# Loading and starting a hybrid encoder's input projection with four panels at once, and moving one PSUM copy to the front of its step

**Profiler page.** One profiled execution on the slowest core, in us unless ns is written; L12 is line 12 of the kernel. 1 busy time (PEld: TensorE's weight loads), 2 busy tenths in 40 slices (PEclk: granted clock), 3 DMA queues, 4 the chain that ended last, 5 costly groups with the idle time before them and its releaser, 6 DMA issues.

```text
span 391.4 us, 6344 instructions; the slowest of 8 cores (387.9 to 391.4 us)
## 1 busy us (share of the span) xinstructions
PE 377.0 (96%) x2546; PEld 370.9 (95%) x2546; DVE 226.1 (58%) x331; ACT 182.4 (47%) x298; POOL 74.4 (19%) x101
## 2 busy tenths in 40 slices
PE   6999989999999999999999999999999999999990
PEld 2999989999999999999999999999999999999980
DVE  2778861458794698776756756656655344244203
ACT  3867782729673377455334244243252433233200
POOL 0237477203000042111211211112112000000000
PEclk9999989999999999999999999999999999999996
DMA  7999967828434334556443443444545355351004
GB/s 218 314 336 340 307 215 247 293 99 279 136 120 128 108 118 134 178 170 207 159 147 127 163 160 114 157 162 135 151 152 159 113 161 162 107 162 54 2 0 135
DMA packets 18893, 64.86 MB, mean 166 GB/s; under 512 B 2224, under 2 KB 2992, under 8 KB 18736
## 3 DMA queue, kind: packets, MB, share of 16 engines
q1 hardware_dynamic: 18288, 63.39, 50.8%
q10 hardware_dynamic: 432, 0.68, 0.6%
q0 software_dynamic: 144, 0.39, 0.3%
HBM read 63.14 MB, written 1.32 MB: 165 GB/s over the span
## 4 chain that ended last, share of the span: by engine, by line
PE 84%; DMA 9%; DVE 2%; ACT 1%; issue 1%; SPq 0%; POOL 0%; DVEq 0%; POOLq 0%; ACTq 0%
PE bank L151 25%; PE bank L152 25%; PE bank L153 25%; PE bank L1138 8%; DMA x_raw_sb<-x_tiles 7%; DMA w_raw_sb<-w_in_panels 2%; DVE w_lo_sb L778 1%; ACT w_hi_sb L574 1%; DVE residual_sb L1049 1%; PE bank L1146 1%; PE bank L1101 0%; ACT square_junk_sb L582 0%; SPq L408 0%; PE bank L1316 0%; SPq L422 0%
## 5 line engine op out<-in xcount | busy, mean ns | idle before, releaser
L778 DVE TENSOR_TENSOR w_lo_sb<-w_raw_sb,w_hi_sb 128x1024 fp32r<-128x1024 f32 (+2 forms) x90 | 121.9, 1371 | 63.4 <-ACT w_hi_sb L574 63.4
L151 PE MATMUL bank<-v_hi_sb,w_hi_sb 128*128 128x322 f32 x352 | 109.8, 312 | 0.0
L153 PE MATMUL bank<-v_hi_sb,w_lo_sb 128*128 128x322 f32 x352 | 109.6, 311 | 0.0
L152 PE MATMUL bank<-v_lo_sb,w_hi_sb 128*128 128x322 f32 x352 | 109.5, 311 | 0.0
L574 ACT ACTIVATE w_hi_sb<-w_raw_sb 128x1024 fp32r<-128x1024 f32 (+2 forms) x90 | 90.6, 1025 | 1.4 <-DMA w_raw_sb<-w_in_panels 1.3
L152 PEld LDWEIGHTS bank<-v_lo_sb,w_hi_sb 128*128 128x128 f32 x352 | 66.5, 189 | 0.1
L153 PEld LDWEIGHTS bank<-v_hi_sb,w_lo_sb 128*128 128x128 f32 x352 | 66.5, 189 | 0.0
L151 PEld LDWEIGHTS bank<-v_hi_sb,w_hi_sb 128*128 128x128 f32 x352 | 66.3, 188 | 0.1
L151 PE MATMUL bank<-act_hi_sb,w_hi_sb 128*128 128x322 f32 x176 | 54.8, 311 | 0.0
L152 PE MATMUL bank<-act_lo_sb,w_hi_sb 128*128 128x322 f32 x176 | 54.7, 311 | 0.0
L153 PE MATMUL bank<-act_hi_sb,w_lo_sb 128*128 128x322 f32 x176 | 54.7, 311 | 0.0
(11 more groups left out here) (135 smaller groups left out, 478.6 us busy)
## 6 DMA issues: line engine op xcount, KB each, us to landing
w_raw_sb<-w_gu_panels SPq DMA_DIRECT2D x44, 512.0 KB, 3.3
w_raw_sb<-w_down_blocks SPq DMA_DIRECT2D x22, 512.0 KB, 4.2
x_raw_sb<-x_tiles SPq DMA_DIRECT2D x20, 512.0 KB, 8.3
w_raw_sb<-w_in_panels SPq DMA_DIRECT2D x12, 512.0 KB, 11.6
w_raw_sb<-w_out_panels SPq DMA_DIRECT2D x5, 512.0 KB, 5.2
own_tokens_sb<-own SPq DMA_DIRECT2D x4, 400.0 KB, 8.7
residual_sb<-residual SPq DMA_DIRECT2D x1, 1288.0 KB, 9.5
w_raw_sb<-w_out_panels SPq DMA_DIRECT2D x3, 384.0 KB, 6.3
```

The costliest lines, as they stand in the source:

```text
L151: pe.matmul(out, w[0], x[0], start=first, stop=False, skip_group_check=True)
L152: pe.matmul(out, w[0], x[1], start=False, stop=False, skip_group_check=True)
L153: return pe.matmul(out, w[1], x[0], start=False, stop=last, skip_group_check=True)
L778: dve.tensor_tensor(w_lo[:, slot(u), 0:n], w_raw[:, u % RAW, 0:n], w_hi[:, slot(u), 0:n].bitcast(F32), ALU.subtract).then_inc(w_lo_made, 1)
```

**Old kernel.**

- median time of 3 runs: 395.83 us (394.76 to 410.19)
- profiled execution: 393.24 us, span of its slowest core (core 0) 391.4 us, of the others 387.9 to 390.9 us
- busy on core 0: TensorE 377.0 us (96%), VectorE 226.1 us (58%), ScalarE 182.4 us (47%), GpSimd 74.4 us (19%)
- DMA, first six of 40 slices: 218, 314, 336, 340, 307, 215 GB/s

**Reference program.**

```python
def _layer(h, norm1_g, w_in, ...):
    u = _rmsnorm(h, norm1_g)
    z = u @ w_in                      # 1024 -> 3*384 + 384 + 256
    xa, gb, gc = ...                  # short convolution, 384 each
    a = gb * _short_conv(gc * xa, conv_w)
    p = _multiscale_pool(xp, pool_w, pool_scale)
    f = _fourier(xf)                  # FFT over all tokens and over 64 features
    mix = jnp.concatenate([_rms(a), _rms(p), _rms(f)], axis=-1) * mix_g
    h = h + mix @ w_out
    v = _rmsnorm(h, norm2_g)
    gate, up = split(v @ w_gate_up)   # 2816 each
    return h + (jax.nn.silu(gate) * up) @ w_down
```

**Patch.** The first four panels run together over k. The host lays out their weights as four whole units, unit i holding k = 2i and 2i + 1 of all four; each is loaded next to the own blocks of the same two k, and ScalarE and VectorE work in the same order, one pair of k at a time, with the squares of the pair in between. The sum of squares for the first norm comes ahead of the head's last k instead of behind panel 3. Tile 0 follows the head directly, tiles 1 and 2 follow panel 4. The load of constant columns is split in two, some later loads change places, and 20 instead of 22 matmuls on zeros run at the start. From step 7 on, ScalarE does the copy of the sample sums first, then all table scales, the first square, the weight splits, and the other squares.

```diff
@@ -78,7 +78,7 @@
 WINDOWS_AT = (2, 5, 7)
 HIGH_AT = (5, 8)
 LOADED_TO = (7, 8, 9, 10, 11, 12, 13, 14, 15, 17, 18, 19, 20)
-SPLIT_FIRST = 3
+FIRST = 4
 SPLIT_TO = (4, 5, 5, 6, 7, 8, 9, 10, 12, 13, 14, 15)
 LAST = PANELS - 1
 PW_UNIT = LAST
@@ -111,7 +111,7 @@
 XRAW, XTAB = 7, 5
 GU_BANKS = 6
 GU_AHEAD, GU_LAG = 5, 3
-WARM = 22
+WARM = 20
 
 
 N_IN, N_POOL, N_CONV, N_FOUR, N_MLP, N_END = range(6)
@@ -272,7 +272,7 @@
 
         cols_landed, ones_landed, resid_landed = sem("cols_landed"), sem("ones_landed"), sem("resid_landed")
         own_landed = [sem(f"own_landed{i}") for i in range(4)]
-        counts_landed = sem("counts_landed")
+        counts_landed, icnt_landed = sem("counts_landed"), sem("icnt_landed")
         rconst_landed, table_landed = sem("rconst_landed"), [sem(f"table_landed{i}") for i in range(len(TABLE_PIECES))]
         w_landed = [sem(f"w_landed{i}") for i in range(RAW)]
         w_first_hi_made, w_first_lo_made = sem("w_first_hi_made"), sem("w_first_lo_made")
@@ -421,23 +421,20 @@
                 def load_own(i):
                     sp.dma_start(xT[:, 2 * i:2 * i + 2, :], c["own"][i, :, :, :]).then_inc(own_landed[i], 16)
 
-                load_unit(0)
-                load_own(0)
-                load_own(1)
-                load_unit(1)
-                load_own(2)
-                load_own(3)
-                load_unit(2)
-                load_unit(3)
+                for i in range(FIRST):
+                    load_unit(i)
+                    load_own(i)
+                sp.dma_start(cols[:, COL_ONES:COL_ICNT], c["columns"][:, COL_ONES:COL_ICNT]).then_inc(ones_landed, 16)
                 load_tile(0)
                 load_table(0)
-                sp.dma_start(cols[:, COL_ONES:COL_N], c["columns"][:, COL_ONES:COL_N]).then_inc(ones_landed, 16)
                 load_unit(4)
                 load_tile(1)
+                load_unit(5)
+                load_tile(2)
                 sp.dma_start(counts[:, :, :, :], c["counts"]).then_inc(counts_landed, 16)
-                for t in range(2, META_TILE):
-                    load_unit(3 + t)
-                    load_tile(t)
+                sp.dma_start(cols[:, COL_ICNT:COL_N], c["columns"][:, COL_ICNT:COL_N]).then_inc(icnt_landed, 16)
+                load_unit(6)
+                load_tile(3)
                 load_tile(META_TILE)
                 load_table(1)
                 for s in range(PANELS):
@@ -445,8 +442,8 @@
                         load_tile(t)
                     for u in range(LOADED_TO[s], LOADED_TO[s + 1]):
                         load_unit(u)
-                    if s in (2, 5):
-                        load_table(2 + s // 5)
+                    if s in (2, 7):
+                        load_table(2 + s // 7)
 
                 for t in TILES_LOADED[PANELS]:
                     load_tile(t)
@@ -527,8 +524,8 @@
                 pool.tensor_tensor(ssum[:, :], ssum[:, :], sq_in(3), ALU.add).then_inc(sq_added, 4)
                 for t in range(3):
                     rms(t)
-                pool.wait_ge(ones_landed, 16)
                 pool.wait_ge(counts_landed, 16)
+                pool.wait_ge(icnt_landed, 16)
                 for s in range(PANELS):
                     if s == PANELS - 4:
 
@@ -622,23 +619,30 @@
                 act.activation(w_hi[:, 0, 0:D // 2], w_raw[:, 0, 0:D // 2], ACT.Copy).then_inc(w_first_hi_made, 1)
                 act.activation(w_hi[:, 0, D // 2:D], w_raw[:, 0, D // 2:D], ACT.Copy).then_inc(w_hi_made, 1)
                 act.wait_ge(cols_landed, 16)
-                for k in range(KD):
-                    if k == KD // 2:
-                        split_units(1)
-                    if k % 2 == 0:
-                        act.wait_ge(own_landed[k // 2], 16)
-                    act.activation(xT_hi[:, k, :], xT[:, k, :], ACT.Copy, scale=col(COL_G1, k)).then_inc(own_hi_made, 1)
-                split_units(2)
-                for k in range(KD):
-                    act.activation(sq_in(k), xT[:, k, :], ACT.Square).then_inc(sq_made, 1)
-                    if k == KD // 2 - 1:
-                        split_units(SPLIT_FIRST)
+                for i in range(FIRST):
+                    act.wait_ge(own_landed[i], 16)
+                    for k in (2 * i, 2 * i + 1):
+                        act.activation(xT_hi[:, k, :], xT[:, k, :], ACT.Copy, scale=col(COL_G1, k)).then_inc(own_hi_made, 1)
+                    act.activation(sq_in(2 * i), xT[:, 2 * i, :], ACT.Square).then_inc(sq_made, 1)
+                    if i + 1 < FIRST:
+                        split_units(i + 1)
+                    act.activation(sq_in(2 * i + 1), xT[:, 2 * i + 1, :], ACT.Square).then_inc(sq_made, 1)
 
                 def tiles(ts):
+
+                    for t in ts:
+                        scales([t])
+                        squares([t])
+
+                def scales(ts):
 
                     for t in ts:
                         if t > 2 and t != META_TILE:
                             scale_table(t)
+
+                def squares(ts):
+
+                    for t in ts:
                         if 0 < t < XT - 2:
                             square_tile(t + 2)
 
@@ -659,7 +663,13 @@
                 for s in range(PANELS):
                     if s == LAST - 1:
                         pool_high(NC_ - 1)
-                    tiles(TILES[s])
+                    if s == SAMPLE_MOVED:
+                        move_sample()
+                    scales(TILES[s])
+                    squares(TILES[s][0:1])
+                    if s >= SAMPLE_MOVED:
+                        split_units(SPLIT_TO[s])
+                    squares(TILES[s][1:])
                     if s in HIGH_AT:
                         pool_high(HIGH_AT.index(s))
                     if s == META_SPLIT:
@@ -669,14 +679,12 @@
                     else:
                         square_tile(0)
                         split_units(SPLIT_TO[0])
-                        square_tile(1)
                         scale_table(0)
                         take_root(N_IN, bank[:, IN_MS_BANK, 0:COLS], COLS, D)
+                        square_tile(1)
                         scale_table(1)
                         square_tile(2)
                         scale_table(2)
-                    if s == SAMPLE_MOVED:
-                        move_sample()
                 tiles(LAST_TILES[0:1])
                 act.wait_ge(pool_made, NC_)
                 square_three(SQ_POOL, pool_out)
@@ -897,11 +905,10 @@
                 first_low(0, w_first_hi_made, w_first_lo_made)
                 first_low(1, w_hi_made, w_lo_made)
                 for k in range(KD):
-                    if k == KD // 2:
-                        split_units(1)
+                    if k and k % 2 == 0:
+                        split_units(k // 2)
                     dve.wait_ge(own_hi_made, k + 1)
                     low_part(xT_lo[:, k, :], xT[:, k, :], col(COL_G1, k), xT_hi[:, k, :]).then_inc(own_lo_made, 1)
-                split_units(SPLIT_FIRST)
 
                 dve.wait_ge(sq_made, 6)
                 chain.step(dve.tensor_tensor(newton[:, :], sq_in(4), sq_in(5), ALU.add))
@@ -1074,16 +1081,21 @@
 
                 def head_panels():
 
-                    outs = [panel_out(s) for s in range(2)]
+                    outs = [panel_out(s) for s in range(FIRST)]
                     for k in range(KD):
-                        if k % (KD // 2) == 0:
-                            pe.wait_ge(w_lo_made, 2 * k // KD + 1)
-                            if k == 0:
-                                pe.wait_ge(w_first_lo_made, 1)
+                        if k == KD - 1:
+                            pe.wait_ge(ones_landed, 16)
+                            sum_of_squares(N_IN, bank[:, IN_MS_BANK, 0:COLS], [(sq_added, SQ_IN + KD, ssum[:, :])])
                         pe.wait_ge(own_lo_made, k + 1)
-                        for s in range(2):
-                            at = s * D // 2 + P * (k % (KD // 2))
-                            weights = [w[:, 2 * k // KD, at:at + P] for w in (w_hi, w_lo)]
+                        if k == 0:
+                            pe.wait_ge(w_first_lo_made, 1)
+                        elif k % 2 == 0:
+                            pe.wait_ge(w_lo_made, k // 2 + 1)
+                        for s in range(FIRST):
+                            if k == 0 and s == FIRST // 2:
+                                pe.wait_ge(w_lo_made, 1)
+                            at = s * D // FIRST + P * (k % 2)
+                            weights = [w[:, k // 2, at:at + P] for w in (w_hi, w_lo)]
                             ins = split_product(pe, outs[s], weights, own(s, k), k == 0, k == KD - 1)
                             if k == KD - 1:
                                 ins.then_inc(work_done, 1)
@@ -1147,13 +1159,11 @@
                     ins.then_inc(ms_done, 1)
 
                 head_panels()
-                for s in range(2, PANELS):
+                tile(0)
```

(10 more changed lines are left out.)

**Estimate beforehand.** The prediction took TensorE to bound the kernel. It took 2.2 us for the copy and 0.5 us for the head, together 2.7 us, off 395.8 us to reach 393.1 us, range 390.8 to 395.6 us.

**Effect.** The edit saved 1.0% of the run time.

The kernel with the change takes 0.9895 of the time of the kernel before, 95% interval 0.9865 to 0.9926: 0.9895 x 395.5 = 391.4 us, 4.2 us less (2.9 to 5.3). That is faster, and by less than 2%.

What follows compares the result with a forecast made beforehand.

Steps and rivals of the forecast that it cites:

- TensorE sets the time: Whole kernel: TensorE bounds the time; core 0, the slowest, has few waits in its first 145 us.
- the copy waited because of its place: ScalarE before the prompt's meta product: sample-sum copy ran behind a delayed square and weight split; TensorE waited 1.4 us.
- the gap is paid twice on core 0: At the prompt's meta product: 1.45 us of waiting plus 1.6 us of slow matmuls, 3.0 us back.
- 2.2 us for the copy on the slowest core: At the meta product: copying first saves 3.0 us on core 0, counted as 2.2 us because the slowest core decides.
- 0.5 us for the head in which four panels run together: First four panels: weights and own blocks needed half as fast, removing gaps on other cores; counted 0.5 us.
- the sum of squares ahead of the last k would not wait: Inside the head: squares summed at about 22 us, before the last step at 23.6 us, so no wait.
- two warming matmuls fewer lengthen the first wait by 0.6 us: Kernel start: two fewer warming matmuls only make the first wait about 0.6 us longer.
- The way to the other side: In the head: longer pause or late sum of squares brings a gap and half clock (3.0 us), tiles wait; 397.5 us.

**Why the prediction was right, and where its terms were too small.**

The main cause of the gain is the copy of the sample sums out of PSUM. In the kernel before it stood behind the square of a tile, which waited for its load until 47.1 to 49.3 us by core; with the copy alone put first, everything else as before, the kernel took 0.9932 of the time (0.9916 to 0.9948), 2.7 us less, and TensorE's wait for it, 0.5 to 2.4 us by core, was gone. The whole change measured 0.9895 (0.9865 to 0.9926), 4.2 us less.

- That TensorE sets the time and that its gaps, not the number of its matmuls, can be won back. Right: TensorE does the same products; its gaps changed.
- That the copy waited because of its place, not because its input was late. Right. Before, on core 0, the sample sums were done at 46.3 us; ScalarE stood idle for 1.72 us, squared tile 8 (128 tokens of x) at 48.32 us, split a weight unit, and copied at 50.32 us:

```profile
45.31 1.00 PE L1101 MATMUL bank<-meta_table_scaled_sb,meta_parts_sb 96*128 96x128 f32 x8
...
49.38 1.04 ACT L574 ACTIVATE w_hi_sb<-w_raw_sb 128x1024 fp32r<-128x1024 f32 x1
```

After, the copy ran at 44.42 us and the same square at 48.82 us. With the copy put in the middle of the step, behind one square and ahead of tile 8's, the wait was gone on all eight cores too. ScalarE did not go around the waiting square, though the copy's input was ready. The Trainium skill states in "PSUM — Partial Sum Buffer", section "Engine vs sequencer instructions", that ScalarE's queue is strict FIFO. The traces agree, with the 1.72 us of core 0.
- What held the copy was the wait for the tile together with the work behind it, and no run took away one of them alone. An estimate from the rows of the kernel before: without the idle time (0.75 to 2.16 us by core) TensorE would have waited at most 0.3 us for the copy, and without the 2.0 us of square and split at most 0.4 us; either would have been enough on core 0.
- That the gap is paid twice on core 0 (1.45 us of waiting and 1.6 us of slow matmuls). Right, with 1.5 us for the second: the same 32 matmuls went from 5.30 to 3.79 us and the clock from 51 to 56 us from 0.67 to 1.00.
- 2.2 us for the copy on the slowest core. About right: the copy alone gave 2.7 us (2.0 to 3.3).
- 0.5 us for the head in which four panels run together. This is the term that was furthest off, by being too small and perhaps by being counted apart. The stage from the first panel product to the prompt's meta product took 42.3 us before (mean of 8 cores), 41.3 us with the copy alone, 42.1 us with the change but the copy left at the end of its step (6 cores), and 40.6 us with the whole change (14 cores). So the head is worth 0.7 us in this stage once the copy no longer waits, and about 0.2 us without it. The forecast went by the gaps that it saw before, 0 on core 0 and up to 0.9 us on others. They were 0.3 to 0.9 us on five cores ahead of the second half of k, as on core 5, and 0.3 and 0.6 us ahead of tile 0 on two:

```profile
13.47 0.40 PE L151 MATMUL bank<-own_tokens_hi_sb,w_hi_sb 128*128 128x340 f32 x1 [0.92 <-DVE own_tokens_lo_sb L784]
```

Tile 0's wait was there on three of eight cores with the copy alone (0.4 to 0.7 us) and on none with the whole change.
- Whether the head's gain is given back as a longer wait for the copy, while that wait is there, is not shown. Over all cores the wait was no longer with the head (1.2 us in the mean of 6) than before (1.27 us). But two of the six had run at half clock at the start and came late. The other four came to the meta product 0.4 us earlier, counted from the first product, than the seven such cores before, and waited 1.7 us instead of 1.4 us. That points to it, on few cores.
- That the sum of squares ahead of the last k would not wait. Right: on core 5 the head's first product began at 10.13 us and the sum of squares at 23.91 us, 13.8 us for seven steps or 1.97 us each, with no gap.
- That two warming matmuls fewer lengthen the first wait by 0.6 us. Not seen: the wait was 0.9 us in the mean of eight cores in both kernels, and three cores show the first product right behind or within 0.4 us of the warming, at 7.3 to 8.4 us. When the first load lands differs by more than the 0.6 us.
- The way to the other side, a new gap with half clock in the head, did not come in the kernel after. Its 397.5 us is 4.4 us above the forecast, and only 3.0 us of that had a source. A wait ahead of the first product with half clock behind it came both with the head (2.9 us, then 0.66 from 10 to 15 us, on one core) and in the kernel before (2.1 us, then 0.66, on core 1), so it is not the head's.

The predicted time of 393.1 us lies above the measured 391.4 us (390.2 to 392.6) and inside the stated range of 390.8 to 395.6 us. The predicted sum of 2.7 us is below the measured interval of 2.9 to 5.3 us. How much of the remaining 1.5 us is the head's is open: the intervals of the copy alone and of the whole change touch, and with the change but the copy left in its place only one time was measured, 1.9 us under the kernel before.

The spans of the profiled executions differ by less, 391.4 and 389.8 us on the slowest core, because the end of the kernel took part of the gain back. The last dense product ended at 377.9 us in the mean of eight cores before, at 376.0 us with the copy alone and at 375.3 us with the whole change, so 1.9 and 2.6 us earlier. From there to the end, the last norm and the stores, took 11.8 us before and 12.7 us after. One part of that shows in the last six small matmuls, which took 1.52 instead of 0.85 us on five of eight cores after and on two before:

```profile
382.63 0.85 PE L1316 MATMUL bank<-conv_out_sb,rstd_mix_sb 128*128 128x128 f32 x6 [1.34 <-DVE rstd_mix_sb L811]
```

```profile
377.80 1.52 PE L1326 MATMUL bank<-conv_out_sb,rstd_mix_sb 128*128 128x128 f32 x6 [1.34 <-DVE rstd_mix_sb L819]
```

These are core 0 before and core 0 after. Why the end is longer is open.

**What to carry to other kernels.**

When an engine works in program order, look at what stands ahead of a short instruction that another engine waits for: here a wait for a load of 0.8 to 2.2 us and 2.0 us of work behind it held a copy of 1.06 us. Moving it needs no first place, only a place ahead of the uncertain load. Two gains on one path need not add one by one: work brought forward ahead of a fixed landing time can be given back as a longer wait, so measure both together and each alone.

**What the runs showed of the hardware.**

The granted clock of TensorE did not follow the length of the gap ahead of it. In the kernel before, a gap of 1.45 us on core 0 was followed by 0.67 over the next five microseconds, and one of 2.42 us on core 4 by 1.00. A first wait of 2.00 us on core 0 left 1.00 behind it, one of 2.07 us on core 1 left 0.66. Over the other kernels one of 1.82 us (with the copy in the middle of its step, core 7) left 0.66 and one of 2.18 us (whole change, core 2) left 1.00. These are windows of the kernel before (core 1 from 10 us, core 4 from 51 us; the clock is third from the end):

```profile
10.00:15.00 5.00, 5.00 (x22) 4.99 (x21) 3.73 (x6) 3.60 (x6) 0.00 (x0) 0.66 0.99 315
```

```profile
51.00:56.00 5.00, 3.46 (x30) 3.49 (x31) 4.33 (x8) 3.13 (x7) 3.27 (x6) 1.00 0.91 280
```

Core 4 was busy for 3.46 of its five microseconds and ran at full clock in them. Core 1 was busy for all five and got 22 products done, where core 0 did 30 in the same window at a clock of 1.00. So a gap's second price can be present or absent on a core. Behind the wait for the copy it was 1.5 us on core 0 and 1.65 us on core 6 (32 matmuls in 5.44 instead of 3.79 us), and nothing on the other six, and eight cores of one execution show more of that than the slowest one alone.
